# K and V first in four pairs of k, Q in two large transfers, in the opening of a hybrid decoder layer

### Which function is being tuned?

```python
xn = rms_norm(x, norm_g)                       # 2048 x 1024
proj = xn @ w_in                               # 1024 x 3328
q, k, v, g_attn, b_gate, c_gate, h_in, g_conv = split(proj)
q, k = partial_rope(q), partial_rope(k)        # first 16 of each 64
attn = sliding_window_sink_attention(q, k, v, sinks)   # window 128, 8 heads, 2 kv heads
y_attn = attn * silu(g_attn)
y_conv = b_gate * causal_short_conv(c_gate * h_in, conv_w) * silu(g_conv)
out = rms_norm(x + concat(y_attn, y_conv) @ w_out, final_g)
```

### What was edited?

K and V now come in four pieces of two k tiles each, with all of x; Q comes behind them in two pieces of four k tiles (four items, 512 columns in each partition, 2048-byte packets) and is multiplied in slots 4 and 5. The low parts of K and V are signalled when they are done, and those of Q when theirs are. The small transfer of norm_g is issued ahead of the first of x. The warm-up has 24 matmuls instead of 12, the rope transposes stand ahead of Q's product, and the order of later items and the slots of the small steps are drawn anew.

```diff
--- before.py
+++ after.py
@@ -53,7 +53,7 @@
 
 
 
-ITEMS = [('K', 0), ('V', 0), ('Q', 0), ('Q', 1), ('Q', 2), ('Q', 3), ('G', 0), ('H', 0), ('C', 0), ('G', 2), ('H', 1), ('G', 1), ('C', 1), ('H', 2), ('B', 0), ('C', 2), ('H', 3), ('B', 1), ('C', 3), ('G', 3), ('A', 0), ('B', 2), ('A', 1), ('A', 2), ('B', 3), ('A', 3), ('O', 0), ('O', 4), ('O', 1), ('O', 6), ('O', 2), ('O', 3), ('O', 5), ('O', 7)]
+ITEMS = [('K', 0), ('V', 0), ('Q', 0), ('Q', 1), ('Q', 2), ('Q', 3), ('G', 0), ('H', 0), ('C', 0), ('G', 2), ('H', 1), ('G', 1), ('C', 1), ('H', 2), ('B', 0), ('B', 1), ('C', 2), ('H', 3), ('C', 3), ('G', 3), ('A', 0), ('B', 2), ('A', 1), ('B', 3), ('A', 3), ('A', 2), ('O', 0), ('O', 1), ('O', 4), ('O', 5), ('O', 2), ('O', 3), ('O', 6), ('O', 7)]
 N = len(ITEMS)
 SPAN = {"K": W, "V": W, "C": CT, "H": CT, "Q": T, "A": T, "B": T, "G": T}
 
@@ -66,9 +66,12 @@
 
 FIRST = 6
 
-PIECES = [(0, 1, 0, 2), (0, 1, 2, 6), (1, 2, 0, 2), (1, 2, 2, 6), (2, 4, 0, 2), (2, 4, 2, 6), (4, 6, 0, 2),
-          (4, 6, 2, 6), (6, 8, 0, 2), (6, 7, 2, 6), (7, 8, 2, 6)]
+KV_PIECES = [(k0, k1, 0, 2) for k0, k1 in ((0, 2), (2, 4), (4, 6), (6, 8))]
+Q_PIECES = [(k, k + 4, 2, 6) for k in range(0, KT, 4)]
+PIECES = KV_PIECES + Q_PIECES
 assert [kind for kind, _ in ITEMS[:FIRST]] == ["K", "V"] + ["Q"] * PAIRS
+Q_SLOTS = range(FIRST - len(Q_PIECES), FIRST)
+PIECE_OF_SLOT = {s: len(KV_PIECES) + i for i, s in enumerate(Q_SLOTS)}
 LAST = 3
 assert all(kind == "O" for kind, _ in ITEMS[N - LAST:])
 
@@ -88,37 +91,40 @@
 LO_AHEAD = 3
 
 
-SQUARES_AFTER = {6: 0, 8: 1}
-SQUARE_SLOT = [2, 3]
-ROPE_TABLE_SLOT = 6
+SQUARES_AFTER = {1: 0, 3: 1}
+Q_HI_AHEAD = 4
+Q_LO_AHEAD = 3
+ROPE_TURN_SLOT = 4
+SQUARE_SLOT = [4, 4]
+ROPE_TABLE_SLOT = 5
 SUM_SLOT = 6
 SUM_AT = 0
 MEAN_SLOT = 5
 SPREAD_SLOT = 7
-SPREAD_AT = 4
-R_SLOT = 7
+SPREAD_AT = 3
+R_SLOT = 5
 
 EARLY_GATE_SLOT = {('G', 0): 8}
 
-K_OUT_SLOT = 6
-V_HIGH_SLOT = 6
+K_OUT_SLOT = 5
+V_HIGH_SLOT = 5
 Q_OUT_SLOT = [6, 8]
 V_LOW_SLOT = 6
 K_ROPE_SLOT = 7
-Q_ROPE_SLOT = [8, 9]
-K_TURN_SLOT = 8
+Q_ROPE_SLOT = [8, 8]
+K_TURN_SLOT = 9
 Q_TURN_SLOT = [9, 11]
-QK_TURN_AT = 2
-K_HIGH_SLOT = 8
+QK_TURN_AT = 3
+K_HIGH_SLOT = 9
 Q_HIGH_SLOT = [9, 12]
 K_LOW_SLOT = 9
 Q_LOW_SLOT = [12, 12]
 K_SPREAD_SLOT = 12
-QK_SLOT = [13, 14, 16, 19]
-TURN_SLOT = [15, 17, 19, 22]
-PV_SLOT = [19, 21, 23, 24]
-TURN_AT = 7
-PV_AT = 4
+QK_SLOT = [13, 14, 17, 19]
+TURN_SLOT = [16, 17, 19, 22]
+PV_SLOT = [19, 22, 24, 25]
+TURN_AT = 5
+PV_AT = 0
 assert all(ITEMS[s][0] != "O" for s in [*TURN_SLOT, *PV_SLOT, SUM_SLOT, SPREAD_SLOT])
 for slots in (Q_OUT_SLOT, Q_ROPE_SLOT, Q_TURN_SLOT, Q_HIGH_SLOT, Q_LOW_SLOT, QK_SLOT, TURN_SLOT, PV_SLOT):
     assert list(slots) == sorted(slots)
@@ -129,14 +135,15 @@
 assert all(ITEMS.index((kind, n)) < ITEMS.index((kind, n + 1)) for kind in "HCB" for n in range(3))
 APPLIED = [ITEMS.index(i) + 2 if i[0] == "A" else ITEMS.index(("B", i[1])) + 1 for i in GATES]
 assert all(at <= ITEMS.index(later) for at, later in zip(APPLIED, GATES[TH:]))
-ROWS_SLOT = 30
-G_FIN_SLOT = 25
-SINK_SLOT = 8
+ROWS_SLOT = 27
+G_FIN_SLOT = 26
+SINK_SLOT = 12
+assert ROPE_TURN_SLOT <= FIRST
 assert SINK_SLOT < QK_SLOT[0]
-WARM_UP = 12
+WARM_UP = 24
 
 STEPS_ROPE = 4
-ROPE_AFTER = 10
+ROPE_AFTER = 4
 HALF = ROT_DIM // 2
 ROPES = TILES * 2 * ROT_DIM
 STEPS_CONV = CONV_K
@@ -647,12 +654,12 @@
                 act.wait_ge(made, MADE.index(ITEMS[j]) + 1)
                 act.activation(mix_hi[:, tile], y[:, tile], ACT.Copy).then_inc(mix_hi_done, 1)
 
-            act.dma_start(x[:, 0:1], x_t[:, 0:1]).then_inc(x_piece_in[0], 16)
             act.dma_start(g_in[:, :], g_in_t).then_inc(g_in_in, 16)
+            act.dma_start(x[:, 0:2], x_t[:, 0:2]).then_inc(x_piece_in[0], 16)
             act.wait_ge(zeroed, 1)
             act.activation(ones[:, :], zeros[:, :], ACT.Exp)
             act.wait_ge(g_in_in, 16)
-            for i in range(len(PIECES)):
+            for i in range(len(KV_PIECES)):
                 split_piece(i)
                 if i in SQUARES_AFTER:
                     square_half(SQUARES_AFTER[i])
@@ -681,6 +688,8 @@
                         q_rows_out(b)
                 if s in TURN_SLOT:
                     high_p(TURN_SLOT.index(s))
+                if s + Q_HI_AHEAD in Q_SLOTS:
+                    split_piece(PIECE_OF_SLOT[s + Q_HI_AHEAD])
                 if FIRST <= s + HI_AHEAD < N:
                     split_w(s + HI_AHEAD)
                 if gate_at(s) is not None:
@@ -740,10 +749,10 @@
                                              x_hi[:, k].bitcast(F32), ALU.mult, ALU.subtract)\
                         .then_inc(x_lo_done, 1)
                 dve.wait_ge(w_hi_piece, i + 1)
-                last = i == len(PIECES) - 1
+                last = k1 == KT
                 dve.tensor_tensor(w_split[:, j0:j1, 1, rows], w_raw[:, j0:j1, rows],
                                   w_split[:, j0:j1, 0, rows].bitcast(F32), ALU.subtract)\
-                    .then_inc(w_lo if last else w_lo_piece, FIRST if last else 1)
+                    .then_inc(w_lo if last else w_lo_piece, j1 - j0 if last else 1)
 
             def add_squares(i):
 
@@ -995,6 +1004,8 @@
                 for b in range(BLOCKS):
                     if s == Q_LOW_SLOT[b]:
                         low_q(b)
+                if s + Q_LO_AHEAD in Q_SLOTS:
+                    split_piece(PIECE_OF_SLOT[s + Q_LO_AHEAD])
                 if FIRST <= s + LO_AHEAD < N:
                     split_w(s + LO_AHEAD)
 
@@ -1048,23 +1059,24 @@
         def _(pe):
             PASSES = ((0, 0), (0, 1), (1, 0))
 
-            def first_products():
-
-                for i, (k0, k1, j0, j1) in enumerate(PIECES):
-                    if i < len(PIECES) - 1:
-                        pe.wait_ge(w_lo_piece, i + 1)
-                    else:
-                        pe.wait_ge(w_lo, FIRST)
-                    for k in range(k0, k1):
+            def piece_product(i):
+
+                k0, k1, j0, j1 = PIECES[i]
+                if k1 < KT:
+                    pe.wait_ge(w_lo_piece, i + 1 - (j0 > 0))
+                else:
+                    pe.wait_ge(w_lo, j1)
+                for k in range(k0, k1):
+                    if j0 == 0:
                         pe.wait_ge(x_lo_done, k + 1)
-                        for b in range(TILES) if j0 == 0 else range(1, TILES):
-                            dst = kv_out[b] if j0 == 0 else q_out[b - 1]
-                            for n, (v, w) in enumerate(PASSES):
-                                mm = pe.matmul(dst, (x_hi, x_lo)[v][:, k, b * P:(b + 1) * P],
-                                               w_split[:, j0:j1, w, k * P:(k + 1) * P],
-                                               start=k == 0 and n == 0, stop=k == KT - 1 and n == 2)
-                    if k1 == KT:
-                        mm.then_inc(proj_done, j1 - j0)
+                    for b in range(TILES) if j0 == 0 else range(1, TILES):
+                        dst = kv_out[b] if j0 == 0 else q_out[b - 1]
+                        for n, (v, w) in enumerate(PASSES):
+                            mm = pe.matmul(dst, (x_hi, x_lo)[v][:, k, b * P:(b + 1) * P],
+                                           w_split[:, j0:j1, w, k * P:(k + 1) * P],
+                                           start=k == 0 and n == 0, stop=k == KT - 1 and n == 2)
+                if k1 == KT:
+                    mm.then_inc(proj_done, j1 - j0)
 
             def product(j, inside):
                 pe.wait_ge(*lo_done(j))
@@ -1213,11 +1225,11 @@
             for _ in range(WARM_UP):
                 pe.matmul(ps_t[:, 0:W], k_st[:, 0, 0:P], k_st[:, 0], start=True, stop=True)
 
-            first_products()
+            for i in range(len(KV_PIECES)):
+                piece_product(i)
 
             pe.wait_ge(consts_made, 5)
-            turn_ropes()
-            for s in range(FIRST, N - LAST):
+            for s in range(Q_SLOTS[0], N - LAST):
                 inside = {}
                 if s == SUM_SLOT:
                     inside[SUM_AT] = [sums]
@@ -1234,7 +1246,14 @@
                     inside.setdefault(TURN_AT, []).append(lambda: turn_p(TURN_SLOT.index(s)))
                 if s in QK_SLOT:
                     scores(QK_SLOT.index(s))
-                if ITEMS[s][0] == "O":
+                if s == ROPE_TURN_SLOT:
+                    turn_ropes()
+                if s in Q_SLOTS:
+                    for at in sorted(inside):
+                        for step in inside[at]:
+                            step()
+                    piece_product(PIECE_OF_SLOT[s])
+                elif ITEMS[s][0] == "O":
                     out_product(s)
                 else:
                     product(s, inside)
```

### What did one profiled run look like?

How to read it: one execution, slowest core, us unless ns; L and a number is a source line. 1 busy time by engine, 2 the same in 40 slices (tenths; PEclk the granted TensorE clock), 3 DMA queues, 4 the chain that set the end, 5 groups by cost and what they waited for, 6 DMA issues and landing times.

```text
span 131.3 us, 2677 instructions; the slowest of 8 cores (128.4 to 131.3 us)
## 1 busy us (share of the span) xinstructions
PE 118.8 (90%) x822; PEld 111.3 (85%) x822; DVE 92.7 (71%) x168; ACT 85.6 (65%) x180; POOL 28.1 (21%) x39
## 2 busy tenths in 40 slices
PE   4709999999999999999999999999999999999910
PEld 4609898897999999999999999999989888888900
DVE  1035565599758799998989797699678989902660
ACT  3152595925699977739897796679999574302361
POOL 3000000000202004000237049924592000000530
PEclk9975699999999999999999999999999999999995
DMA  1889999818999999844449556406695000000044
GB/s 34 135 216 204 320 303 247 276 48 176 312 301 267 266 356 388 216 142 147 160 111 232 141 165 175 150 0 211 190 356 212 0 2 2 0 5 0 0 160 160
DMA packets 11055, 22.27 MB, mean 170 GB/s; under 512 B 1424, under 2 KB 6288, under 8 KB 11040
## 3 DMA queue, kind: packets, MB, share of 16 engines
q1 hardware_dynamic: 10608, 21.76, 56.0%
q10 hardware_dynamic: 432, 0.33, 1.3%
HBM read 21.04 MB, written 1.05 MB: 168 GB/s over the span
## 4 chain that ended last, share of the span: by engine, by line
PE 88%; DMA 5%; issue 2%; DVE 1%; ACT 1%; POOLq 0%; ACTq 0%; DVEq 0%
PE ps_proj L1085 44%; PE ps_s L1063 9%; PE ps_s L1190 8%; DMA g_in<-in_g_in_t 5%; PE ps_t L1190 4%; PE ps_s L1152 3%; PE ps_o L1182 3%; PE ps_t L1063 3%; PE ps_o L1063 2%; PE ps_proj L1063 2%; PE ps_r L1190 2%; PE ps_o L1190 2%; PE ps_t L1167 1%; PE ps_r L1094 1%; PE ps_o L1134 0%
## 5 line engine op out<-in xcount | busy, mean ns | idle before, releaser
L1085 PE MATMUL ps_proj<-x_hi,w_split 128*128 128x256 f32 (+1 forms) x320 | 60.9, 285 | 0.0
L1085 PEld LDWEIGHTS ps_proj<-x_hi,w_split 128*128 128x128 f32 x320 | 50.7, 190 | 0.2
L1085 PE MATMUL ps_proj<-x_lo,w_split 128*128 128x256 f32 (+1 forms) x160 | 45.2, 282 | 0.0
L731 DVE TENSOR_TENSOR w_split<-w_raw,w_split 128x1024 fp32r<-128x1024 f32 x28 | 34.4, 1237 | 1.0 <-ACT w_split L516 0.9
L516 ACT ACTIVATE w_split<-w_raw 128x1024 fp32r<-128x1024 f32 x28 | 29.1, 1053 | 5.1 <-DMA w_raw<-in_w_items 2.5
L1085 PEld LDWEIGHTS ps_proj<-x_lo,w_split 128*128 128x128 f32 x160 | 30.4, 190 | 0.2
L456 POOL TENSOR_TENSOR x<-x,r_all 128x256 f32<-128x256 f32 x4 | 5.5, 1376 | 30.0 <-DVE x L861 30.0
L744 DVE TENSOR_TENSOR w_split<-w_raw,w_split 128x512 fp32r<-128x512 f32 (+2 forms) x11 | 7.9, 737 | 5.5 <-ACT w_split L527 5.5
L1063 PE MATMUL ps_s<-w_split,x_hi 128*128 128x512 f32 x32 | 10.8, 422 | 0.0
L739 DVE SCALAR_TENSOR_TENSOR x_lo<-x,g_in,x_hi 128x384 fp32r<-128x384 f32 x8 | 4.7, 614 | 8.7 <-ACT x_hi L524 8.7
L1190 PE MATMUL ps_s<-w_split,mix_hi 128*128 128x512 f32 x32 | 9.2, 394 | 0.0
(11 more groups left out here) (147 smaller groups left out, 224.1 us busy)
## 6 DMA issues: line engine op xcount, KB each, us to landing
w_raw<-in_w_items SPq DMA_DIRECT2D x30, 512.0 KB, 6.9
w_raw<-in_w_items SPq DMA_DIRECT2D x7, 256.0 KB, 10.3
x<-in_x_t SPq DMA_DIRECT2D x3, 384.0 KB, 11.3
x<-in_g_final SPq DMA_DIRECT2D x1, 512.0 KB, 6.1
q_rows<-in_x_own SPq DMA_DIRECT2D x1, 512.0 KB, 5.1
probs<-in_x_own SPq DMA_DIRECT2D x1, 512.0 KB, 5.4
out<-q_rows SPq DMA_DIRECT2D x2, 256.0 KB, 2.1
w_raw<-in_w_items SPq DMA_DIRECT2D x2, 128.0 KB, 6.0
```

What stands on the lines that cost most here:

```text
L731: dve.tensor_tensor(w_split[:, j % SPLIT, 1], w_raw[:, j % RAW], w_split[:, j % SPLIT, 0].bitcast(F32), ALU.subtract).then_inc(w_lo, 1)
L1085: mm = pe.matmul(bank(j), w_split[:, j % SPLIT, w, k * P:(k + 1) * P], (x_hi, x_lo)[v][:, k, W - n:], start=k == 0 and i == 0, stop=k == K ...
```

### How long did it take before?

| what | before |
|---|---|
| median of the runs | 132.61 us |
| the profiled execution's own time | 132.9 us |
| span of its slowest core (core 2) | 131.3 us |
| spans of the eight cores | 128.4 to 131.3 us |
| PE busy | 118.8 us (90%) |
| DVE busy | 92.7 us (71%) |
| ACT busy | 85.6 us (65%) |
| DMA moved | 22.27 MB, 170 GB/s on average |
| mean granted TensorE clock, core 2 | 0.961 |

### Faster or slower?

Change in run time: +3.9%.

The changed kernel took 137.93 us (median) against 132.68 us for the kernel before on the same chip: ratio 1.0393, interval 1.0367 to 1.0419, 5.25 us slower. The prediction was 131.8 us, in a range of 129.8 to 133.8.

A forecast was written before the change was run, and what follows sets the result against it. TensorE was taken to bound the kernel from its first product on, 90% busy, so only the opening could move. The terms -2.7 + 0.8 + 1.7 - 0.6 = -0.8 us gave 131.8 us, range 129.8 to 133.8.

The forecast's parts named there:

- the start: Opening: the first piece needs 640 KB instead of 320 KB, so the first product comes near 10.7 us, 0.8 us later.
- the clock: Opening: 12 more warm-up matmuls shorten PE's idle gap, so the granted clock probably holds and 2.7 us come back.
- the wait for Q: Between K and V's products and Q's: PE done near 19.5 us, Q ready near 21.2, a 1.7 us wait.
- the rope transposes: Ahead of Q's product: 0.6 us of them now hidden inside PE's wait for Q.
- this way out: Opening: the clock falls again, Q's split still late; KV ends near 22.4, Q near 33.4, total about 133.9 us.
- The redrawn order of later items: Behind the opening: the new order sits where nothing waits, so its effect is zero.
- a gap near 2.2 us: Between warm-up, lasting to about 8.5 us, and first product: the idle left, with the clock probably holding.
- Q's first half was put at 21.2 us: Opening: Q's first megabyte lands at 16 to 18 us and, after the splits, is ready near 21.2 us.

### Why was the prediction wrong?

The changed kernel took 137.93 us against 132.68, where 131.8 was forecast. The main cause has two parts. In the new opening TensorE (PE) has its first product 3.5 us later (12.5 against 9.0 us) and its clock falls as it did before, so its first projection begins 2.9 us later (34.95 against 32.1 us; all medians of eight cores). And the redrawn order makes two new waits of TensorE in the middle, with 2.0 us more behind the opening.

On the slowest core the forecast's terms for the opening came out so: the start cost 2.66 us where 0.8 was forecast; the clock gave back nothing, where 2.7 was forecast; the wait for Q was zero and not 1.7, because K's and V's product itself ended at 24.0 us, later than Q was ready; and the rope transposes, with no wait to hide in, saved nothing, where 0.6 was forecast. That gives the 2.7 us by which its first projection moved (33.39 to 36.11). The forecast had named this way out, at 133.9 us, but with a start at 10.7 us and no loss behind the opening. Its own steps also differ by 0.3 us from its sum: with Q ending 0.1 us after the old end and 0.6 us of transposes hidden, the gain is 0.5 and not 0.8.

**The redrawn order of later items was given zero, and it is some 2 to 3 of the 5.25 us lost.** The step was that nothing waits behind the opening, since PE was busy there and its only waits were ahead of the first product. That was true of the old order and says nothing of a new one. With the order put back and the new opening kept, the median span of a core was 132.45 us instead of 135.3, 2.85 us less, and one execution took 135.72 us, 3.6 us over the kernel before. With the order alone on the old opening the median span was 133.4 against 130.0: 3.4 us more. In the trace it is PE waiting 1.33 us at 84.3 us for ScalarE's normalised probabilities, whose scores the new order makes one slot later, and 0.95 us at 92.7 us for VectorE to release a bank, the place into which TensorE writes its next product. VectorE is busy for only 68% of the span and is late here all the same: it idled 2.60 us for ScalarE's copy of the turned probabilities, and then had seven operations, 4.6 us, ahead of the one that releases the bank:

```profile
87.37 0.69 DVE L938 TENSOR_TENSOR pt_lo<-ps_t,pt_hi 128x512 fp32r<-128x512 f32 x1 [2.60 <-ACT pt_hi L620]
...
90.40 1.23 DVE L740 TENSOR_TENSOR w_split<-w_raw,w_split 128x1024 fp32r<-128x1024 f32 x1
91.55 0.48 DVE L870 SCALAR_TENSOR_TENSOR x<-u,taps,x 128x256 f32<-128x256 f32 x1
91.94 0.42 DVE L854 TENSOR_TENSOR gate_th<-ps_proj,r_half 128x256 f32<-128x256 f32 x1
```

Moving only the scores of that attention unit back by one slot made it worse (139.97 us): the first wait went, and waits of 2.4 and 1.1 us on VectorE came. Which of the other moves would mend it was not tried.

**The first product was put at 10.7 us and came at 12.52 us** on the slowest core (11.35 to 12.7 on all). The step sized the delay by the wider splits, and these did cost 0.8 us: from ScalarE's first split to the first product it was 1.94 us before and 2.74 after. What it left out was that the first split itself starts later, at 9.78 us instead of 7.92. Before, it waited for the 4 KB of norm_g, and x's first 192 KB had landed sooner, 5.3 us after issue. Now it waits for x, whose 384 KB on ScalarE's queue took 8.2 us, while SyncE's queue had the later weights and x in flight. With the first piece of x, K and V halved, ScalarE's first split came at 6.5 to 7.6 us and the first product at 8.2 to 9.5 us. The Trainium skill, page "DMA: Bandwidth & Descriptors", section "Queues, rings and completion order", says that each DMA engine takes turns between the queues that have work. The trace agrees as far as it goes: some 1.7 MB had been moved by 10 us (the GB/s of its stretches summed), and x's first 384 KB were complete only then; it does not show the turns themselves. Whether x would land sooner from the other queue was not tried.

**The clock was to hold, for 2.7 us back.** It held on one core of eight. The warm-up did end early, at 7.6 us (8.5 forecast), but the gap was 4.88 us and not 2.2, and the clock fell to 0.50 as before. Nor do the traces bear out that a gap near 2.2 us would have kept it. A core of the kernel before fell to 0.50 after a gap of only 1.79 us, and one with the new opening and the old order after 1.91 us, while a core of the changed kernel kept 1.00 with a gap of 2.86 us. The rows are of core 0 of the kernel before and of core 2 of the changed kernel: the first product, and then a stretch of it with its length, PE's busy time, the granted clock, the DMA share and GB/s:

```profile
7.75 0.48 PE L1063 MATMUL ps_t<-w_split,x_hi 128*128 128x256 f32 x2 [1.79 <-DVE w_split L744]
11.00:12.00 1.00, 1.00 (x6) 0.50 1.09 391
...
11.35 0.47 PE L1075 MATMUL ps_t<-w_split,x_hi 128*128 128x256 f32 x2 [2.86 <-DVE w_split L753]
13.00:14.00 1.00, 1.00 (x11) 1.00 1.06 402
```

So the length of this one gap does not decide it alone, and what does stays open. What the term was worth was wrong as well. With 54 warm-up matmuls, enough to leave no gap, the clock was full, and the median span fell by 0.55 us only: the longer warm-up itself held the first product until 12.7 to 14.0 us, and on five of eight cores PE then waited 0.4 to 1.6 us for Q. The core that kept its clock without this waited 1.2 us for Q.

**Q's first half was put at 21.2 us and was ready at 22.96 us.** The splits were a little shorter than forecast, 1.90 us on ScalarE and 2.29 on VectorE against 2.12 and 2.46. What was late was their start: ScalarE had worked without a pause since x landed at 9.78 us, and came to Q at 18.68 us, where the forecast implies 16.6. On the slowest core this cost nothing, since K and V ended later still, but it is the floor of the new opening and the reason why an earlier start or a full clock gives so little back. K and V alone are 8.6 us of products at full clock for 2.5 MB of x and weights; the 11.0 us of Q stand all behind them. The old opening let Q's products fill the time in which x was still arriving. Starting 3 us sooner, with the first piece halved and Q left as it was, made the kernel slower, 140.72 us (one execution): PE idled 3.0 us ahead of Q, and the clock was 0.50 for its product. With Q in four pieces on top, the same early start gave 136.82 us. Even then the first projection starts 0.9 us later than in the old opening, at a full clock on seven of eight cores, since PE waits between the pieces of K and V in place of working on Q.

Against these, the gains were small: with the new opening and the old order the rest of the span was 0.4 us shorter than before. The stretch from 26 to 30 us, in which the DMA engines moved 105 and then 0 GB/s before, has 223 and 106 GB/s after, as an earlier give-back of the buffers would make it, though no run has that alone; PE was waiting for nothing there before.

### What carries over to other kernels?

A profile in which the bounding engine has no waits says that the present order has no exposed wait; a new order has to be checked for each chain against its own slots, above all where an engine that takes its work in order sits between two others. Where loads pace the start, look at how much matmul work each arriving megabyte brings: putting the light part first leaves the heavy part behind the last load. And ask what the critical engine does if it gets to the next stage sooner; if it idles there, the clock can take more than the earlier start gave.

### What was not expected of the hardware?

An early start can cost time through the clock. With the first piece halved, four cores idled 2.97 to 3.04 us ahead of Q. On two of them the granted clock was 0.50 for some six microseconds of Q's product, on one for some three, and on one it stayed at 1.00. The same spread is there ahead of K and V: a gap of 2.86 us left the clock at 1.00 on one core, gaps of 1.79 and 1.91 us were followed by 0.50 on others, and on several cores with gaps of 3 to 5 us the record showed the fall only when PE had begun again.

The records can also show 1.00 where the matmuls run at half speed. They do during the first warm-up matmuls, though the first 12 took 0.32 us each and the next 12 about 0.17. And core 4 of the kernel before shows 1.00 through its first products, while its pairs of 256-column matmuls took 0.63 us until 14.7 us and 0.40 from there on. There the durations, not the granted clock, tell the level.
